# Twenty up-projection pairs of a two-layer trunk, taken two at a time in 26 block products

**Profile.** One profiled execution on the slowest core, in us unless ns is written; L12 is line 12 of the kernel. 1 busy time (PEld: TensorE's weight loads), 2 busy tenths in 40 slices (PEclk: granted clock), 3 DMA queues, 4 the chain that ended last, 5 costly groups with the idle time before them and its releaser, 6 DMA issues.

```text
span 2207.8 us, 34548 instructions
## 1 busy us (share of the span) xinstructions
PE 2176.3 (99%) x11792; PEld 1676.5 (76%) x11792; DVE 1251.6 (57%) x2181; ACT 541.1 (25%) x1150; POOL 1075.9 (49%) x1188
## 2 busy tenths in 40 slices
PE   9999999999999999999999999999999999999996
PEld 6676787777777777777776767777777777777775
DVE  4844675333677666661267447643336776666523
ACT  2453353111131111100135534521111411111002
POOL 4121136576646666633342111466767376665251
PEclk9999999999999999999999999999999999999998
DMA  6222114222132222122142222122221322221211
GB/s 227 96 82 68 43 65 145 77 68 85 58 128 77 76 76 76 70 75 78 39 148 93 64 69 100 65 98 72 86 77 58 111 80 83 83 77 72 79 65 50
DMA packets 53577, 184.36 MB, mean 84 GB/s; under 512 B 7426, under 2 KB 28930, under 8 KB 40002
## 3 DMA queue, kind: packets, MB, share of 16 engines
q1 hardware_dynamic: 53152, 181.31, 23.9%
q10 hardware_dynamic: 290, 1.29, 0.1%
HBM read 173.39 MB, written 9.18 MB: 83 GB/s over the span
## 4 chain that ended last, share of the span: by engine, by line
PE 92%; DVE 5%; ACT 2%; issue 1%; DMA 0%; ACTq 0%; SPq 0%; DVEq 0%
PE ps L1353 26%; PE ps L1235 23%; PE ps L1395 17%; PE ps L951 5%; PE ps L1022 3%; PE ps L985 2%; PE ps L974 2%; PE ps L1561 1%; PE ps L1173 1%; PE ps L1425 1%; PE ps L1006 1%; PE ps L1151 1%; PE ps L994 1%; PE ps L1547 1%; PE ps L1074 1%; PE ps L1037 1%
## 5 line engine op out<-in xcount | busy, mean ns | idle before, releaser
L1353 PE MATMUL ps<-lq,mreg 128*128 128x288 f32 x1008 | 251.3, 406 | 0.0
L1749 ACT ACTIVATE r<-ps 128x288 f32<-128x288 f32 (+8 forms) x266 | 114.3, 434 | 492.3 <-PE ps L1235 255.8
L1353 PEld LDWEIGHTS ps<-lq,mreg 128*128 128x128 f32 x1008 | 191.5, 190 | 52.9
L1353 PE MATMUL ps<-xT,wring 128*128 128x288 f32 x672 | 169.8, 406 | 0.0
L1353 PEld LDWEIGHTS ps<-xT,wring 128*128 128x128 f32 x672 | 127.7, 190 | 35.3
L1235 PE MATMUL ps<-r,kbuf 128*128 128x288 f32 x576 | 143.6, 406 | 0.0
L2113 ACT ACTIVATE r<-r 128x592 f32<-128x592 f32 x44 | 30.7, 697 | 424.8 <-DVE r L2818 424.8
L1235 PEld LDWEIGHTS ps<-r,kbuf 128*128 128x128 f32 x576 | 109.4, 190 | 30.2
L3008 POOL TENSOR_TENSOR kbuf<-o_mla 128x288 f32<-128x288 f32 x42 | 33.3, 793 | 199.8 <-DVE o_mla L2782 149.0
L1235 PE MATMUL ps<-xT,wring 128*128 128x288 f32 x512 | 129.6, 406 | 0.0
L1235 PEld LDWEIGHTS ps<-xT,wring 128*128 128x128 f32 x512 | 97.1, 190 | 27.6 <-issue 0.9
(11 more groups left out here) (499 smaller groups left out, 4843.6 us busy)
## 6 DMA issues: line engine op xcount, KB each, us to landing
wring<-w_stream SPq DMA_DIRECT2D x98, 1024.0 KB, 4.8
side<-w_stream SPq DMA_DIRECT2D x18, 704.0 KB, 4.3
r<-pages_in SPq DMA_DIRECT2D x80, 128.0 KB, 2.3
vbuf<-w_stream SPq DMA_DIRECT2D x12, 512.0 KB, 3.1
r<-w_stream SPq DMA_DIRECT2D x12, 512.0 KB, 3.6
wring<-w_stream SPq DMA_DIRECT2D x8, 704.0 KB, 4.0
r<-w_stream SPq DMA_DIRECT2D x6, 704.0 KB, 4.0
mreg<-pages_in SPq DMA_DIRECT2D x32, 128.0 KB, 2.0
```

What stands on the lines that cost most here:

```text
L1353: mm = pe.matmul(up_sum[name], ws[:, k * P:(k + 1) * P], xs[:, k, :], start=(k == 0), stop=(k == HK - 1))
L1749: return act.activation(out, in_, func, **more)
```

**Old kernel.**

| | before |
|---|---|
| time, median of 3 runs | 2209.62 us |
| span of the profiled execution | 2207.8 us |
| TensorE busy | 2176.3 us (99%) |
| VectorE busy | 1251.6 us (57%) |
| GpSimd busy | 1075.9 us (49%) |
| ScalarE busy | 541.1 us (25%) |
| TensorE on the chain that ended last | 92% |
| line 1353 (product of an up pair, and others of its line) on that chain | 26% |

**Task.**

```python
def conv_ffn(x, buf, w_up, conv_w, conv_b, w_down):
    T = x.shape[1]
    up = x @ w_up                     
    ext = jnp.concatenate([buf, up], axis=1)
    h = conv_b + sum(ext[:, j:j + T] * conv_w[j] for j in range(CONV_W))
    g, u = jnp.split(h, 2, axis=-1)
    return (jax.nn.silu(g) * u) @ w_down, ext[:, -(CONV_W - 1):]
```

**Patch.** The first pair and the last one stay as they were. The twenty between go two at a time. The four output tiles of such a group, times four quarters of the contraction, times the two halves of the columns, would be 32 block products of two matmuls; they are made as 26, over 28 weight sums of 256 columns (GpSimd, per group) and 18 sums of the activations (once per layer, thirteen by VectorE and five by GpSimd). All eight PSUM banks hold one product each in turn. ScalarE copies nine products out of PSUM; VectorE makes 26 sums and the 8 that write the tiles. The convolution of a group runs one group later: ScalarE scales each of the three taps (the first with the bias), VectorE adds the second and third with two plain additions per tile, where before it did one scaling and two scale-and-add steps. ScalarE also copies the history columns and the last columns, which GpSimd did. The loops over pairs are unrolled, and the raw weights of two groups lie in four slots.

```diff
+            def up_group(l, g):
+                raw, s, xu, xc = raw_units(g), gr_s, gr_xu, gr_xc
+                def part(at, w, x, start, stop):
+                    for k in range(2):
+                        mm = pe.matmul(piece(at), w[:, k * P:(k + 1) * P], x[:, k, :], start=(start and k == 0),
+                                       stop=(stop and k == 1))
+                    mm.then_inc(gr_summed.sem, 1)
...
+                pe.wait_ge(*gr_added.at(l, added(g, "c10a")))
+                pe.wait_ge(*gr_weights.at(l, sums(g, 13)))
+                x_wait(g, 11)
+                part(0, s[13], xc[11], True, True)
+                pe.wait_ge(*gr_added.at(l, added(g, "e15a")))
+                pe.wait_ge(*gr_weights.at(l, sums(g, 14)))
+                x_wait(g, 13)
+                part(2, s[4], xc[13], True, True)
...
+                def conv_t1(g, m):
...
+                    copy(gr_tmp[m % 2], conv_x[m][:, 1:CX - 1], scale=vec_at(V_CW + 2 * KF, m, g)
+                         ).then_inc(gr_kept.sem, 1)
...
-                        dve.tensor_scalar(out, src[:, 0:CX - 2], scalar(col), scalar(V_CB + x * KF + u),
-                                          ALU.mult, ALU.add).then_inc(conv_step.sem, 1)
-                        dve.wait_ge(*conv_step.at(l, i * 8 + 4 * u + 2 * x + 1))
-                        dve.scalar_tensor_tensor(out=out, in0=src[:, 1:CX - 1], scalar=scalar(col + 2 * KF),
-                                                 in1=out, op0=ALU.mult, op1=ALU.add).then_inc(conv_step.sem, 1)
...
+                def conv_a1(g, m):
+                    if exists(f"a1{m}", g):
+                        dve.wait_ge(*gr_kept.at(l, kept(g, f"t1{m}")))
+                        out = conv_h[m][:, 0:CX - 2]
+                        dve.tensor_tensor(out, out, gr_tmp[m % 2], ALU.add).then_inc(gr_added.sem, 1)
...
+                        dve.tensor_tensor(val[4], piece(7), val[1], ALU.add).then_inc(gr_added.sem, 1)
...
+                        dve.tensor_tensor(val[5], val[5], val[4], ALU.add).then_inc(gr_added.sem, 1)
...
-                s1, s2, s3, s4 = up_s[u]
-                pool.tensor_tensor(s1, w21, w22, ALU.add).then_inc(up_s_ready.sem, 1)
...
+                pool.wait_ge(*gr_summed.at(l, made(g, 0)))
+                pool.wait_ge(*gr_weights.at(l, sums(g, 10)))
+                pool.tensor_tensor(s[0], raw[3][0], s[10], ALU.add).then_inc(gr_weights.sem, 1)
```

More of the change, by code:

```diff
@@ L199, with exists, counts, kept @@
 (D_11A, D_11, D_12A, D_12B, D_22A, D_U2, D_12, D_U3, D_22, D_21A, D_21, N_D) = tuple(range(1, 12)) + (11,)
+N_GROUPS = KF // 2 - 1
+N_PRODUCTS, N_SUMS, N_X_SUMS = 26, 28, 18
+X_BY_POOL = (5, 6, 7, 15, 16)
+KEPT = (("e21", 1), ("h01", 1), ("t11", 1), ("last0", 1), ("e22", 0), ("h02", 1), ("t20", 1), ("h03", 1),
+        ("t21", 1), ("last1", 1), ("e20", 0), ("t12", 1), ("silu0", 1), ("t13", 1), ("e19", 0), ("t22", 1),
+        ("t23", 1), ("silu1", 1), ("e18", 0), ("e24", 0), ("e17", 0), ("e23", 0), ("e25", 0), ("h00", 0),
+        ("t10", 0),)
+ADDED = (("c11b", 1), ("e16a", 1), ("c12b", 1), ("c02c", 1), ("e8b", 1), ("a10", 1), ("c03b", 1), ("c13b", 1),
[5 rows of a table added]
+def exists(name, g):
+    if 0 <= g < N_GROUPS:
+        return True
+    if name[0] in "ce":
+        return False
+    pair = int(name[-1]) // (1 if name[:-1] in ("last", "silu", "mul") else 2)
+    return (g, pair) in ((-1, 1), (N_GROUPS, 0))
+def counts(steps):
+    at = {}
+    for f in range(N_GROUPS + 2):
+        for name, back in steps:
+            if exists(name, f - back):
+                at[f - back, name] = len(at) + 1
+    return at
+KEPT_AT, ADDED_AT = counts(KEPT), counts(ADDED)
+UNIT_DONE = [["c00c", "c01d", "c02c", "c03b"],
+             ["c10b", "c11b", "c12b", "c13b"]]
+LAST_SIDE, LAST_ADDED = 4, "c13b"
+HISTORY_AT = {at: n + 1 for n, at in enumerate(at for at in KEPT_AT if at[1][:2] == "h0")}
+def kept(g, name):
+    return KEPT_AT[g, name]
+def added(g, name):
+    return ADDED_AT[g, name]
+def made(g, k):
+    return N_PRODUCTS * g + k + 1
+def sums(g, k):
+    return N_SUMS * g + k + 1
 class Signal:
@@ L364, in build @@
         pool_last = r2[:, o:o + 540].rearrange("p (g n c) -> p g n c", g=4, n=9)
-        conv_x = [[r2[:, (2 * b + x) * CX:(2 * b + x + 1) * CX] for x in range(2)] for b in range(2)]
-        conv_h = [[r2[:, (4 + 2 * b + x) * CX:(5 + 2 * b + x) * CX] for x in range(2)] for b in range(2)]
+        conv_x = [r2[:, m * CX:(m + 1) * CX] for m in range(4)]
+        conv_h = [r2[:, (4 + m) * CX:(5 + m) * CX] for m in range(4)]
         state_p = state_buf.rearrange("p (h v) -> p h v", h=4)
@@ L375, in build, with raw_units @@
                                         for i in range(4)]
-        up_v = [kbuf[:, u * HALF:(u + 1) * HALF] for u in range(2)]
+        UNIT = 2 * P
+        gr_s = [mreg[:, i * UNIT:(i + 1) * UNIT] for i in range(18)]
+        gr_xu = [[xT[:, 2 * q:2 * q + 2, i * HALF:(i + 1) * HALF] for q in range(4)] for i in range(2)]
+        gr_xc = [ap.rearrange("p (k t) -> p k t", k=2) for ap in (
+            own_lev[:, 2 * T:3 * T],
+            side[:, 0 * T:1 * T],
+            own_lev[:, 3 * T:4 * T],
+            side[:, 1 * T:2 * T],
+            side[:, 2 * T:3 * T],
+            side[:, 3 * T:4 * T],
+            lq[:, 0 * T:1 * T],
+            lq[:, 1 * T:2 * T],
+            lq[:, 2 * T:3 * T],
+            lq[:, 4 * T:5 * T],
+            lq[:, 3 * T:4 * T],
+            lq[:, 5 * T:6 * T],
+            own_lev[:, 4 * T:5 * T],
+            lq[:, 6 * T:7 * T],
+            own_lev[:, 5 * T:6 * T],
+            lq[:, 7 * T:8 * T],
+            own_lev[:, 0 * T:1 * T],
+            own_lev[:, 1 * T:2 * T])]
+        gr_tmp = [o_mla_flat[:, x * (CX - 2):(x + 1) * (CX - 2)] for x in range(2)]
+        RAW_SIDE = 4 * T
+        RAW_CUT = 7 * UNIT
+        raw_tail = r2[:, 8 * CX + 4 * HALF:8 * CX + 4 * HALF + UNIT]
+        gr_val = [r2[:, 8 * CX + i * HALF:8 * CX + (i + 1) * HALF] for i in range(4)]
+        gr_val += [o_mla_flat[:, 2 * (CX - 2) + i * HALF:2 * (CX - 2) + (i + 1) * HALF] for i in range(3)]
+        gr_val += [vbuf[:, 2 * KF * 34 + i * HALF:2 * KF * 34 + (i + 1) * HALF] for i in range(3)]
+        def raw_units(g):
+            if g % 2:
+                pairs = [[ap[:, o:o + UNIT] for o in range(0, LOAD, UNIT)] for ap in (kbuf, w_slot[0])]
+            else:
+                pairs = [[w_slot[1][:, o:o + UNIT] for o in range(0, LOAD, UNIT)],
+                         [side[:, RAW_SIDE + o:RAW_SIDE + o + UNIT] for o in range(0, RAW_CUT, UNIT)] + [raw_tail]]
+            return [[pairs[m // 2][4 * (m % 2) + q] for m in range(4)] for q in range(4)]
         out_t = [ap.rearrange("p (k t) -> p k t", k=HK) for ap in (
@@ L509, in build @@
         layer_done = signal("layer_done", 5)
-        w_ready = [signal(f"w_ready{i}", 16 * DOWN0 // 2) for i in range(2)]
+        w_ready = [signal(f"w_ready{i}", 16 * (UP0 // 2 + N_GROUPS // 2 + 1)) for i in range(2)]
         first_ready = [signal(f"first_ready{i}", 16) for i in range(len(FIRST_PARTS) - 1)]
@@ L654, in taken_at, with raw_ready, x_sum_at, piece @@
             return (tile_act if CONSUMER[tile] == "act" else tile_dve).at(l, taken(tile))
+        def raw_ready(l, g):
+            if g % 2:
+                return [gr_raw_kbuf.at(l, 16 * (g // 2 + 1)), w_ready[0].at(l, 16 * (UP0 // 2 + 2 + g // 2))]
+            return [w_ready[1].at(l, 16 * (UP0 // 2 + 1 + g // 2)), gr_raw_side.at(l, 32 * (g // 2 + 1))]
+        def x_sum_at(l, j):
+            if j in X_BY_POOL:
+                return gr_x_pool.at(l, X_BY_POOL.index(j) + 1)
+            return gr_x_dve.at(l, [i for i in range(N_X_SUMS) if i not in X_BY_POOL].index(j) + 1)
+        def piece(b):
+            return bank[b][:, 0:HALF]
         def quad_of(which, m):
@@ L895, in _ @@
                     load_after(l, n, LOAD)
[L897 to L908, removed]
+                sp.wait_ge(*tile_ready.at(l, TILE_LN1 + 2))
+                load_up(l, 3, kbuf[:, 0:LOAD], gr_raw_kbuf)
+                sp.wait_ge(*up_summed.at(l, 7))
+                load_up(l, 4, w_slot[0], w_ready[0])
+                for g in range(2, N_GROUPS):
+                    sp.wait_ge(*gr_summed.at(l, made(g - 2, N_PRODUCTS - 1)))
+                    if g % 2:
+                        load_up(l, 2 * g + 1, kbuf[:, 0:LOAD], gr_raw_kbuf)
+                        load_up(l, 2 * g + 2, w_slot[0], w_ready[0])
+                    else:
+                        load_up(l, 2 * g + 1, w_slot[1], w_ready[1])
+                        load_side(l, 2 * g + 2)
+                sp.wait_ge(*gr_summed.at(l, made(N_GROUPS - 2, N_PRODUCTS - 1)))
+                load_up(l, KF - 1, w_slot[1], w_ready[1])
+                load_down(l, 2)
+                sp.wait_ge(*gr_summed.at(l, made(N_GROUPS - 1, LAST_SIDE)))
+                load_down(l, 0)
+                load_down(l, 1)
+                sp.wait_ge(*gr_summed.at(l, made(N_GROUPS - 1, N_PRODUCTS - 1)))
+                load_down(l, 4)
```

(229 more changed lines are left out.)

709 lines of the change are left out of this document (507 added, 202 removed), and 5 rows, old and new, of the table ADDED.

**After the run.** Change in run time: +5.3%.

| | before | after |
|---|---|---|
| time, median | 2209.25 us | 2325.3 us (2323.9 to 2326.99) |
| span of the profiled execution | 2207.8 us | 2323.3 us |
| TensorE busy | 2176.3 us (99%) | 2182.6 us (94%) |
| VectorE busy | 1251.6 us (57%) | 1515.7 us (65%) |
| ScalarE busy | 541.1 us (25%) | 805.1 us (35%) |

Both medians are of four runs. The ratio is 1.0529, with a 95% interval of 1.0514 to 1.0544: 116 us slower. The first lines are of the page after: busy time, and the span in 40 slices, each digit a busy share in tenths.

A forecast was written before the change was run, and what follows sets the result against it. TensorE bounded the kernel before and alone would give about 2171 us; the limit was expected to move to VectorE, slowed beside GpSimd. About 4 us more per group than before, +80 us over twenty groups, gave 2288 us, range 2180 to 2345.

The forecast's parts named there:

- TensorE's own work falls by 2 us per group: Twenty groups: two pairs cost TensorE 27.2 us, a group's 52 matmuls 25.2 us; 39 us removed in all.
- about 20 us for its 44 steps: VectorE per group: PSUM sums 5.5 us, SBUF sums and tile writes 7.4, tap adds and multiplies 7.0.
- 2 more for dependent neighbours: VectorE per group: an estimated 2 us for dependent neighbours, on top of about 20 us for its steps.
- 30 to 32 us: VectorE's time per group once most of its 14 us of SBUF sums stretch beside GpSimd's sums.
- 4 us more per group, 80 us in all: TensorE waits for banks to be emptied, about 4 us per group more than before; twenty groups make +80 us.
- stretched VectorE's columns to nearly double: Two-operand SBUF adds beside GpSimd's: VectorE's 576 columns take 1.27 us instead of 0.75, GpSimd's sum 1.24.
- ScalarE was forecast at some 17 us: ScalarE per group: fourteen passes of 592 columns at 0.70 us, nine copies and small ones; no limit.
- The strongest way to a faster kernel: Weight sums fall mostly beside VectorE's PSUM sums and gaps; VectorE under 25 us, time about 2175 us; chance of faster 0.3.

**Why the prediction was right, and where it fell short.**

The main cause: VectorE became the limit of the twenty groups, because its additions of two SBUF operands wait for GpSimd's weight sums. With those sums left out VectorE's work per group fell from 31.0 to 20.8 us, a group took 25.2 us and the kernel 2208.07 us; with the same number of sums of constants, which no product of a group waits for, it took 2324.97 us, as the changed kernel does (2325.3 us).

- That TensorE's own work falls by 2 us per group, from 27.2 to 25.2 us, was right: without GpSimd's sums the groups ran at 25.2 us with TensorE busy throughout.
- That VectorE would need about 20 us for its 44 steps and 2 more for dependent neighbours was close: 20.8 us without GpSimd's sums.
- That beside the sums this becomes 30 to 32 us was right: 31.0 us busy, at a pace of 31.3 us per group in the first layer and 30.7 us in the second. The forecast was 4 us more per group, 80 us in all; the middle groups give 4.2 and 3.6 us above 27.16 us, 77 us over twenty groups.
- The way in which it was derived was not. The prediction stretched VectorE's columns to nearly double. In the trace the extra time goes with the instruction and not with its width: without and with the sums, 592 columns take 769 and 1100 ns, 64 columns 215 and 741 ns. The pair of rows from the kernel before that the stretch was read from shows it too: GpSimd's sum ends at 421.68 + 1.24 = 422.92 us and VectorE's 576-column sum at 422.25 + 1.27 = 423.52, 0.60 us behind. It waited for the sum to end and was not slowed in its columns. That the total still fitted is in part luck: most of the SBUF steps have 288 to 592 columns, where one wait is not far from a doubling.
- ScalarE was forecast at some 17 us and off the limit: 15.0 us. With the scaling of the second and third tap given back to VectorE the kernel took 2320.3 us, so ScalarE's part of the change was worth 5 us at most.
- The step that failed is the sum: it counted twenty equal groups and gave the two ends of the stage no term. The prediction said 2288 us, the kernel took 2325.3 us. In the first layer the first two groups took 35.5 us (from the first product at 659.30) and 34.2 us, 7.0 more than two at the pace of the middle, and the last took 38.8 us, 7.5 more. In the second layer the same readings give 37.1, 34.4 and 39.5 us, 10.0 and 8.8 more. These ends make 33 of the missing 37 us; the rest lies mostly outside the stage.
- The strongest way to a faster kernel, at about 2175 us, would have failed on those ends even with VectorE free: without the sums the kernel only came level with the one before, some 37 us above the 2171 us at which TensorE alone would set the time. Per layer TensorE waited 3.7 us in the last group and 4.1 us just after the start of the down-projection, beside shorter waits in the first group, and was granted 0.64 of its full clock over the 8.2 us after that second wait, so partly its lower level of 1.2 GHz: 22 records took 8.49 us there and the next 22 took 5.50 us.

What the last group's 38.8 us hold can be read in the changed kernel's timeline. The last pair needs four activation sums of 1152 columns. Before the change VectorE made them once per layer, for all cut pairs, in 1.35 us each, at 654 to 661 us, where the pairs begin; now GpSimd makes them beside VectorE's work in the last group:

```profile
963.62 2.61 POOL L3691 TENSOR_TENSOR lq<-xT 128x1152 f32<-128x1152 f32 x1
964.03 2.52 DVE L3338 TENSOR_TENSOR r<-r,vbuf 128x288 f32<-128x288 f32 x1
...
966.19 1.47 POOL L3695 TENSOR_TENSOR mreg<-mreg,wring 128x512 f32<-128x512 f32 x1
966.47 1.83 DVE L3207 TENSOR_TENSOR r<-r,o_mla 128x592 f32<-128x592 f32 x1
967.63 3.14 POOL L3698 TENSOR_TENSOR lq<-xT,lq 128x1152 f32<-128x1152 f32 x1
968.22 2.80 DVE L3198 TENSOR_TENSOR r<-o_mla,r 128x224 f32<-128x224 f32 x1
...
970.94 1.28 DVE L3199 TENSOR_TENSOR r<-o_mla,r 128x64 f32<-128x64 f32 x1
...
972.14 3.20 DVE L3214 TENSOR_TENSOR r<-r,o_mla 128x592 f32<-128x592 f32 x1
```

Read each line's start plus its length: GpSimd's ends are 966.23, 967.66 and 970.77, and VectorE's 966.55, 968.30 and 971.02, each shortly behind. A sum of 224 columns took 2.80 us because it stood behind one of 1152. VectorE's five sums here took 11.6 us together; sums of these forms take 2.6 us without the weight sums in the groups. TensorE's longest wait in the groups, 10.4 us, lies over them, from 965.4 to 975.8 us. The four sums stayed in every kernel that was run: with the weight sums of the groups left out, the last group still took 35.7 us by the same reading where the others took 25.2 us. No run took the four away, so their share of the 38.8 us is argued from these rows, not shown. In the first two groups VectorE also makes thirteen of the eighteen activation sums; without the weight sums these two groups took 28.7 and 25.2 us. What each part of that end costs is not shown either.

**What to carry to other kernels.**

Before work is moved to an idle engine, ask which instructions of the others it will stand beside: 28 short sums per group on GpSimd cost VectorE 10 us in groups that TensorE could run in 25. Count VectorE's instructions with two SBUF operands, not their columns, and give each that meets a GpSimd instruction a wait for what is left of it: here 0.36 us for each of the 28 sums (10.2 us per group), half of the 0.72 us that one takes alone. Sums with one operand in PSUM were free of it, at 445 ns beside the sums and 458 without. And give the ends of a pipelined stage a term of their own in the sum: here they were worth 33 us.

**What the runs showed of the hardware that was not expected.**

The wait is per instruction. A 64-column addition of two SBUF operands took 215 ns with GpSimd idle and 741 ns beside sums of 256 columns; beside a 1152-column sum a 224-column one took 2.80 us. The Trainium skill, page "SBUF — State Buffer", section "SBUF: two separate sides", describes the port pair that VectorE and GpSimd share as an exclusive lock, held for the whole instruction, for VectorE instructions with two SBUF inputs against GpSimd instructions that read SBUF. The trace agrees: VectorE's instructions above end behind GpSimd's by an amount that grows with their own width, 0.25 us for 224 columns, 0.32 for 288 and 0.64 for 592, as if each began its columns when GpSimd was done. By that page of the Trainium skill GpSimd's copies, which read SBUF as well, hold VectorE off in the same way, and the trace of the kernel with copies of 256 columns in place of the weight sums agrees (718 to 724 us):

```profile
718.79 0.40 POOL L3637 COPY mreg<-const 128x256 f32<-128x256 f32 x1
718.90 0.92 DVE L3186 TENSOR_TENSOR r<-r,o_mla 128x592 f32<-128x592 f32 x1
...
720.11 0.76 DVE L3193 TENSOR_TENSOR r<-r,o_mla 128x592 f32<-128x592 f32 x1
720.39 0.74 POOL L3642 COPY mreg<-const 128x256 f32<-128x256 f32 x1 [0.31 <-PE ps L1527]
```

The first copy ends at 719.19 us and the addition behind it at 719.82, again 0.63 us later. In the second pair the addition came first: it took its 0.76 us, and the copy was the one held, 0.74 us in place of 0.40. From 700 to 900 us 97 of VectorE's 280 sums of SBUF operands took over 40 ns more than without GpSimd, by 0.19 us on average; beside the weight sums it was 173 of 219, by 0.41 us. Each of these 270 ended at its width's distance behind a GpSimd instruction. So the copies cost VectorE only 2.1 us per group because they are shorter (0.40 us for one that meets nothing, 0.72 for a sum) and meet fewer of its sums; 64-column additions stayed at 213 ns where no copy ran beside them and took 410 ns where one did.

A scale-and-add and a plain addition of 592 columns took the same 1100 ns beside the sums.

TensorE's granted clock fell behind its waits: 0.95 over two groups in the middle of the changed kernel's first layer, against 1.00 without the sums. VectorE was busy for 61.95 of the 62.80 us there, and no run shows that the lower clock cost time.
